# Turning the scan's x inputs on VectorE and through memory instead of on TensorE

## The diff under test

In the first seven groups the x inputs are no longer turned by TensorE. VectorE turns them in 32x32 blocks (`turn_x`), into the part of `u` where x stood before the convolution. GpSimd stores that to memory in two parts and loads each back in four (`move_x`), so that tokens stand on partitions in `yt`, which the turned y uses too. VectorE reads it from there in sixteen short operations (`xs_back`), which stand behind `bc_out` instead of behind `lo(q + 4, 1)`. The scan stands behind the second quad of x's unit instead of the first. ScalarE waits for the stores before it writes `u` again. The last group keeps TensorE's turns.

```diff
+            def move_x(g):
+                pool.wait_ge(x_turned, g + 1)
+                nc.gpsimd.tensor_tensor(vb[:, 1001:1002], half[:, 0:1], half[:, 1:2], ALU.add)
+                for tt in range(TT):
+                    pool.dma_start(xs_d[:, tt * BLK:(tt + 1) * BLK], u[:, tt * BLK:(tt + 1) * BLK]).then_inc(x_stored[tt], 16)
+                for tt in range(TT):
+                    pool.wait_ge(x_stored[tt], g * 16 + 16)
+                    nc.gpsimd.tensor_tensor(vb[:, 1002 + tt:1003 + tt], half[:, 0:1], half[:, 1:2], ALU.add)
+                    for a in range(4):
+                        pool.dma_start(yt[32 * a:32 * (a + 1), tt * BLK:(tt + 1) * BLK].rearrange("j (b e) -> j b e", b=4),
+                                       bass.AP(xs_d.tensor, tt * BLK + a * P, [[4 * L, 32], [32 * 4 * L, 4], [1, P]]))\
+                            .then_inc(x_moved[tt], 16)
...
-            with nc.gpsimd.Fori(0, GROUPS - 1) as i:
-                exponents(i + 1)
-                move_y(i)
+            move_x(0)
+            with nc.gpsimd.Fori(0, GROUPS - 2) as i:
+                next_exponents(i)
+                move_y(i)
+                move_x(i + 1)
+            next_exponents(GROUPS - 2)
+            move_y(GROUPS - 2)
...
                     hi(q + 8, land(2), 0)
+                    for tt in range(TT):
+                        act.wait_ge(x_stored[tt], g * 16)
                     half_low(q + 6, 1, u_xs[:, 0:2, :])
...
-                pe.wait_ge(te[1], t1_back(g) + 1)
+                pe.wait_ge(xdt_ready, g + 1)
...
-                    half_unit(q, range(4), lambda j: (quad(w_hi, j, 2 * NST), quad(w_lo, j, 2 * NST)), 0, {1: late(back_xs)})
+                    half_unit(q, range(4), lambda j: (quad(w_hi, j, 2 * NST), quad(w_lo, j, 2 * NST)), 0, {})
...
-                half_unit(q + 4, (0, 1), both_wide, 1, {0: late(scan)} if prev else {0: turn_other_rows})
+                half_unit(q + 4, (0, 1), both_wide, 1, {1: late(scan)} if prev else {0: turn_other_rows})
...
+            def turn_x(g):
+                dve.wait_ge(xc_ready, g + 1)
+                for k in range(4):
+                    ins = V.transpose(xct[:, k], xc[:, k, :].rearrange("p (t i) -> p t i", i=32))
+                ins.then_inc(x_turned, 1)
...
             def xs_back(g):
-                for tt in range(TT):
-                    V.tensor_tensor(heads(xdt[:, tt, :]), heads(T[tt][:, :]), by_head(dt[:, tt, :], g), ALU.mult)
-                    ins = V.tensor_tensor(heads(yg[:, tt, :]), heads(T[tt][:, :]), by_head(d_skip, g), ALU.mult)
+                def scaled(dst, tt, factor):
+                    for r in range(2):
+                        for s in range(2):
+                            ins = V.tensor_tensor(in_heads(dst[:, tt, :], r, s), x_rows[:, tt, r, s], by_pair(factor, g, r), ALU.mult)
+                    return ins
+                for tt in range(TT):
+                    dve.wait_ge(x_moved[tt], g * 64 + 64)
+                    ins = scaled(xdt, tt, dt[:, tt, :])
+                    if tt == 0:
+                        own(ins)
+                        V.tensor_tensor(heads(bd), heads(xdt[:, 0, :]), by_head(dte, g), ALU.mult).then_inc(bd_ready, 1)
+                ins.then_inc(xdt_ready, 1)
+                for tt in range(TT):
+                    ins = scaled(yg, tt, d_skip)
+                ins.then_inc(yg_made, 1)
...
                     lo(q + 4, j)
-                    if j == 1 and prev:
-                        xs_back(g - 1)
...
                 if prev:
                     bc_out(g)
+                    xs_back(g - 1)
                 lo(q + 8, 0)
...
                 lo_next(1)
+                if nxt:
+                    turn_x(g)
                 lo_next(2)
```

More of the change, by code:

```diff
@@ L183 @@
 T_PLAN = [("params0", (0, 0, 1, 0)), (N_X, (2,) * 4), ("params", (1, 1, 1, 0)),
-          ("dt", (0, 0, 1, 1)), ("ssd", (GROUPS + 1, 3 * GROUPS, GROUPS + 1, GROUPS + 1)), (N_H1, (1,) * 4),
+          ("dt", (0, 0, 1, 1)), ("ssd", (2, 2 * GROUPS + 1, GROUPS + 1, GROUPS + 1)), (N_H1, (1,) * 4),
           (N_MEM, (2,) * 4), ("xa", (5, 5, 3, 3)), (N_H2, (1,) * 4), ("up1", (FB,) * 4), (N_1, (1,) * 4), ("in2", IN2_TOTAL),
@@ L277, in program @@
         yt = big[:, 7168:8192]
+        x_rows = yt.rearrange("p (t r s k i) -> p t r s k i", t=TT, r=2, s=2, k=4)
+        xct = u[:, 0:1024].rearrange("p (t k i) -> p k t i", t=8, k=4)
         u_xs = u[:, 0:1024].rearrange(bank2, t=L)
@@ L352, in program @@
         x_d = nc.dram_tensor("x_d", (P, TT * D), F32, kind="Internal").ap()
+        xs_d = nc.dram_tensor("xs_d", (P, 4 * L), F32, kind="Internal").ap()
         line_d = nc.dram_tensor("line_d", (AH, BLK), F32, kind="Internal").ap()
@@ L382, in program @@
         bd_ready, yg_ready = sem("bd_ready"), sem("yg_ready")
+        x_turned, x_stored, x_moved, xdt_ready = sem("x_turned"), [sem(f"x_stored{a}") for a in range(TT)], [sem(f"x_moved{a}") for a in range(TT)], sem("xdt_ready")
+        yg_made = sem("yg_made")
         y_turned, y_moved, yt_free = sem("y_turned"), sem("y_moved"), sem("yt_free")
@@ L421, in as_tokens, with t1_off @@
             return a.rearrange("p (t a i) -> p t a i", a=4, t=TT)
-        def t0_back(g):
-            return g + (TB["ssd"][0] + 1)
         def t1_cb(g):
[L427 to L433, removed]
+            return g * 2 + TB["ssd"][1]
+        def t1_off(g, last=False):
+            return g * 2 + (TB["ssd"][1] + (2 if last else 1))
         def col(name, k):
@@ L735, in _, with next_exponents @@
             nc.gpsimd.tensor_tensor(idle[:, 14:15], half[:, 0:1], half[:, 1:2], ALU.add).then_inc(yt_free, 1)
+            def next_exponents(g):
+                pool.wait_ge(tf[3], g + (TB["ssd"][3] + 1))
+                nc.gpsimd.tensor_tensor(idle[:, 0:1], half[:, 0:1], half[:, 1:2], ALU.add)
+                exponents(g + 1)
             exponents(0)
-            with nc.gpsimd.Fori(0, GROUPS - 1) as i:
-                pool.wait_ge(tf[3], i + (TB["ssd"][3] + 1))
-                nc.gpsimd.tensor_tensor(idle[:, 0:1], half[:, 0:1], half[:, 1:2], ALU.add)
-                exponents(i + 1)
+            move_x(0)
+            with nc.gpsimd.Fori(0, GROUPS - 2) as i:
+                next_exponents(i)
                 move_y(i)
+                move_x(i + 1)
+            next_exponents(GROUPS - 2)
+            move_y(GROUPS - 2)
             inverse_root(N_Y)
@@ L1603, in cb_products, with back_last_xs @@
                 nc.tensor.matmul(T[1][:, L:L + P], bc[:, 0, P:2 * P], bc[:, 1, P:2 * P], start=True, stop=True).then_inc(tf[1], 1)
-            def back_xs(g):
-                pe.wait_ge(xc_ready, g + 1)
-                for tt in range(TT):
-                    bank_free(tt, (t0_back, t1_back)[tt](g))
+            def back_last_xs():
+                pe.wait_ge(xc_ready, GROUPS)
+                for tt, use in enumerate((tb[0] + 1, t1_cb(GROUPS - 1) + 1)):
+                    bank_free(tt, use)
                     for k in range(4):
@@ L1612, in back_xs, with off_diagonal @@
                     ins.then_inc(tf[tt], 1)
-            def off_diagonal(g):
+            def off_diagonal(g, last=False):
                 pe.wait_ge(bd_ready, g + 1)
-                bank_free(1, t1_off(g))
+                bank_free(1, t1_off(g, last))
                 nc.tensor.matmul(T[1][:, :], cb_off, bd, start=True, stop=True).then_inc(tf[1], 1)
@@ L1629, in diagonal, with scan @@
                     ins.then_inc(tf[2 + c], 1)
-            def scan(g):
-                off_diagonal(g)
+            def scan(g, last=False):
+                off_diagonal(g, last)
                 diagonal(g)
@@ L1670, in _ @@
             z_out = lambda: pe.wait_ge(proj_evac, E_Z + GROUPS - 1)
-            down("wout", [(0, (0, 1), lambda: pe.wait_ge(xs_joined[1], GROUPS), {1: lambda: back_xs(last)}),
-                          (0, (2,), z_out, {3: lambda: scan(last)}),
+            down("wout", [(0, (0, 1), lambda: pe.wait_ge(xs_joined[1], GROUPS), {1: back_last_xs}),
+                          (0, (2,), z_out, {3: lambda: scan(last, True)}),
                           (1, (0,), tile_one(0), {}),
@@ L2258, in decayed, with by_pair @@
                 ins.then_inc(m_ready, 1)
-            def xs_back(g):
-                for tt in range(TT):
-                    dve.wait_ge(tf[tt], (t0_back, t1_back)[tt](g) + 1)
-                for tt in range(TT):
+            def turn_x(g):
[3 more added lines that the diff above has]
+                ins.then_inc(x_turned, 1)
+            def by_pair(a, g, r):
+                return a[:, bass.ds(g * HPG, HPG)].rearrange("p (k r) -> p k r", r=2)[:, :, r].unsqueeze(2).broadcast_to([P, 4, 32])
@@ new lines, in in_heads @@
+            def in_heads(a, r, s):
+                return a.rearrange("p (k r s i) -> p r s k i", k=4, r=2, s=2)[:, r, s]
+            def xs_back(g):
+                def scaled(dst, tt, factor):
[3 more added lines that the diff above has]
+                    return ins
```

(30 more changed lines are left out.)

## The computation

```python
proj = h @ w_in
z, xbc, dt = jnp.split(proj, [SSD_D_INNER, SSD_D_INNER + SSD_CONV_DIM], axis=-1)
xbc = jax.nn.silu(_causal_dwconv(xbc, conv_w, conv_b)).astype(f32)
xs, bm, cm = jnp.split(xbc, [SSD_D_INNER, SSD_D_INNER + G * N], axis=-1)
...
xdt = xs * dt[..., None]
decay = jnp.exp(jnp.where(causal, a_cs[..., :, None] - a_cs[..., None, :], -jnp.inf))
cb = jnp.einsum('bclgn,bcsgn->bgcls', cm, bm)
y_diag = jnp.einsum('bgjcls,bcsgjp->bclgjp', cb[:, :, None] * decay, xdt)
...
y = y_diag + y_off + xs * d_skip.astype(f32).reshape(G, J)[:, :, None]
y = _rmsnorm(y * jax.nn.silu(z.astype(f32)), norm_g)
return y.astype(h.dtype) @ w_out
```

## Baseline

| | |
|---|---|
| median of 3 runs | 2646.73 us (2645.4 to 2646.84) |
| profiled execution, own time | 2646.47 us |
| span in the profile | 2644.8 us |
| TensorE matmul busy | 2627.6 us (99%), granted clock 0.999 |
| VectorE busy | 1800.3 us (68%) |
| ScalarE busy | 1325.3 us (50%) |
| GpSimd busy | 243.9 us (9%) |
| DMA | 508.13 MB, mean 192 GB/s |

### Profiler output for the unedited kernel

How to read it: one execution, slowest core, us unless ns; L and a number is a source line. 1 busy time by engine, 2 the same in 40 slices (tenths; PEclk the granted TensorE clock), 3 DMA queues, 4 the chain that set the end, 5 groups by cost and what they waited for, 6 DMA issues and landing times.

```text
span 2644.8 us, 38671 instructions
## 1 busy us (share of the span) xinstructions
PE 2627.6 (99%) x14178; PEld 2245.1 (85%) x14178; DVE 1800.3 (68%) x2273; ACT 1325.3 (50%) x1655; POOL 243.9 (9%) x289
## 2 busy tenths in 40 slices
PE   9999999999999999999999999999999999999998
PEld 8888888888888888888888888888888888888887
DVE  6988888855767676767644576765566767676444
ACT  6555554544766555554544464444465454544443
POOL 2433333300000000000000010210000000000000
PEclk9999999999999999999999999999999999999999
DMA  8666666575455555555555475455555555555552
GB/s 248 197 196 217 210 203 213 196 265 194 144 178 188 191 188 192 184 191 185 211 196 191 165 238 183 149 172 202 180 176 190 190 190 190 190 190 208 192 196 103
DMA packets 257451, 508.13 MB, mean 192 GB/s; under 512 B 17190, under 2 KB 113674, under 8 KB 237152
## 3 DMA queue, kind: packets, MB, share of 16 engines
q1 hardware_dynamic: 248880, 476.81, 53.7%
q0 software_dynamic: 8256, 29.75, 3.2%
q10 hardware_dynamic: 240, 0.56, 0.1%
HBM read 499.12 MB, written 4.28 MB: 190 GB/s over the span
## 4 chain that ended last, share of the span: by engine, by line
PE 96%; DVE 2%; ACT 1%; issue 1%; DMA 0%; POOL 0%; SPq 0%; POOLq 0%; ACTq 0%; DVEq 0%
PE PB L1396 14%; PE T L1396 14%; PE T L1755 12%; PE PB L1755 11%; PE PB L1589 10%; PE T L1758 6%; PE PB L1758 6%; PE PB L1592 5%; PE PB L1341 4%; PE PB L1343 4%; PE PB L1342 4%; PE T L1627 1%; PE T L1688 1%; DVE hT L2022 1%; DVE w_lo L1993 0%
## 5 line engine op out<-in xcount | busy, mean ns | idle before, releaser
L1993 DVE TENSOR_TENSOR w_lo<-raw,w_hi 128x2048 fp32r<-128x2048 f32 (+3 forms) x468 | 1046.6, 2243 | 554.2 <-ACT w_hi L839 552.4
L839 ACT ACTIVATE w_hi<-raw 128x2048 fp32r<-128x2048 f32 (+3 forms) x468 | 868.8, 1858 | 872.1 <-PE T L1396 383.7
L1755 PE MATMUL T<-hT,w_hi 128*128 128x512 f32 x1408 | 489.7, 391 | 0.0
L1755 PE MATMUL PB<-hT,w_hi 128*128 128x512 f32 x1280 | 444.6, 391 | 0.0
L1758 PE MATMUL T<-hT,w_lo 128*128 128x256 f32 x1408 | 394.3, 280 | 0.0
L1589 PE MATMUL PB<-hT,w_hi 128*128 128x512 f32 x1184 | 376.1, 399 | 0.0
L1758 PE MATMUL PB<-hT,w_lo 128*128 128x256 f32 x1280 | 358.4, 280 | 0.0
L1755 PEld LDWEIGHTS T<-hT,w_hi 128*128 128x128 f32 x1408 | 263.4, 187 | 58.0
L1396 PE MATMUL PB<-w_hi,hT 128*128 128x512 f32 x1120 | 304.6, 390 | 1.5 <-DVE w_lo L1993 1.5
L1396 PE MATMUL T<-w_hi,hT 128*128 128x512 f32 x1120 | 302.6, 391 | 0.0
L1755 PEld LDWEIGHTS PB<-hT,w_hi 128*128 128x128 f32 x1280 | 239.4, 187 | 52.5
(11 more groups left out here) (324 smaller groups left out, 2547.1 us busy)
## 6 DMA issues: line engine op xcount, KB each, us to landing
raw<-in_ffn_w_up_dram SPq DMA_DIRECT2D x88, 1024.0 KB, 5.0
raw<-in_w_up_dram SPq DMA_DIRECT2D x88, 1024.0 KB, 5.1
raw<-in_ssd_w_in_dram SPq DMA_DIRECT2D x64, 1024.0 KB, 5.4
raw<-in_ffn_w_down_dram SPq DMA_DIRECT2D x44, 1024.0 KB, 4.8
raw<-in_w_down_dram SPq DMA_DIRECT2D x44, 1024.0 KB, 4.8
raw<-in_w_in_dram SPq DMA_DIRECT2D x40, 1024.0 KB, 5.1
raw<-in_ssd_w_out_dram SPq DMA_DIRECT2D x32, 1024.0 KB, 4.9
raw<-in_ssd_w_in_dram SPq DMA_DIRECT2D x64, 256.0 KB, 3.8
```

The lines of the kernel that those rows point to most:

```text
L839: nc.scalar.activation(dst, src, ACT.Copy).then_inc(hi_ready, 1)
L1755: ins = nc.tensor.matmul(banks[f][:, :], wh[:, c, s], both, start=(k == 0), stop=False)
L1993: V.tensor_tensor(dst, src, h.bitcast(F32), ALU.subtract).then_inc(lo_ready, 1)
```

## Timing with the edit

Slower: a run takes 0.57% more time than it did.

| | before | after |
|---|---|---|
| median | 2646.28 us (5 runs, 2645.4 to 2646.84) | 2660.73 us (5 runs, 2659.2 to 2665.16) |
| ratio | | 1.0057, 95% interval 1.0045 to 1.0069 |
| span in the profile | 2644.8 us | 2657.6 us |
| TensorE matmul busy | 2627.6 us | 2624.0 us |
| VectorE busy | 1800.3 us | 1818.2 us |

A forecast was written before the change was run, and what follows sets the result against it. The prediction took TensorE, busy for all 59.07 us of a group, to bound the stage. It summed 2646.7 - 7.3 (turns removed) + 2 (waits) = 2641.4, taken as 2641 us, range 2638 to 2653.

The forecast's parts named there:

- TensorE bounds the stage, and VectorE's total, with 2 to 2.5 us more per group, does not bind: Per group: TensorE busy for all 59.07 us; VectorE's added 2 to 2.5 us fits in its 7.7 us idle.
- The turns on TensorE are worth 7.3 us: TensorE's turns of x: all 64 cost 8.3 us, so removing 56 in seven of eight groups saves 7.3 us.
- Part of the later scan's shift is absorbed, leaving 0.2 to 0.4 us of wait per group and 2 us in all: VectorE's work behind the scan: idle time and earlier joining absorb part of its delay; TensorE waits 2 us in all.
- The shift: Delay of VectorE's work behind the scan: up to 3.5 us, a quad (about 5.6 us) net of scan length and turns.
- the 1.0 us of slack: Between the B and C SiLU's end (360.51) and TensorE's products (361.50): 1 us, which the saving itself eats.
- The strongest way to the other side: Taps keep the whole shift, or x lands late: seven groups wait 2.5 us each, net +10 us, 2657 us; slower overall 0.19.
- x's trip lands just in time: Store and load of x through memory: some 17 us available, DMA engines busy 91% there, expected to land just in time.

## Review

### Why the prediction was wrong

The prediction was 2641 us, range 2638 to 2653, and the kernel took 2660.73.

**Main cause.** Moving the scan one weight quad later put GpSimd's exponents (its load, subtraction and minimum for the next group's decays), which start at the scan's end, on TensorE's path. GpSimd's wide minimum holds VectorE's B and C taps until it is nearly done (one tap 3.63 us beside it, 0.47 us alone), ScalarE's SiLU waits for the taps, and TensorE for the SiLU. With the later scan as the only edit the kernel took 2658.74 us against 2646.33. With the minimum cut from 2048 elements to 8 (the decays are left out of the computation), the later scan alone took 2645.49, and the whole change took 2639.3: the loss was gone. The short minimum in the kernel before gave 2645.50 us against 2645.99, a ratio of 0.9998 with 1 inside its interval. It takes both, the late scan and the wide minimum, to open the wait.

**TensorE bounds the stage, and VectorE's total, with 2 to 2.5 us more per group, does not bind.** Right. VectorE's busy time grew by 17.9 us, holds included. With the short minimum, which takes most of the holds away, it is 1776.2 us with the later scan alone and 1792.9 with the whole change: 16.7 us, 2.4 in each of seven groups, against a forecast of 2 to 2.5; the four turns took 0.40 us each and a short piece 0.28 us. Once the minimum's hold was off, TensorE waited nowhere at the B and C products.

**The turns on TensorE are worth 7.3 us.** Nearly right. With the short minimum on both sides and the scan later on both, taking the turns off is worth 2645.5 - 2639.3 = 6.2 us, about 0.9 us a group. The 130 ns per turn read from busy time was a little more than the turns took from the time.

**Part of the later scan's shift is absorbed, leaving 0.2 to 0.4 us of wait per group and 2 us in all.** This is the step that failed. Set against the changed kernel with the short minimum, whose groups follow each other in 58.97 us (297.86 - 238.89), the changed kernel needs 60.99 (309.64 - 248.65), both taken from one group's B and C products to the next: 2.0 us per group, not 0.3. Summed over the two traces, from 2637.9 to 2657.6 us, the loss of 19.7 us is 1.9 up to the first scan, 4.0 from there to the second, 9.5 over the next five groups, 2.7 from the last scan among the groups to the last B and C products, and 1.6 behind those, where TensorE ran at half clock.

The working counted VectorE's own durations, and took the 6.29 us of the taps as their length. They were 2.9 us of work and 3.4 of hold, and the hold was tied to the scan's end through GpSimd, which the prediction did not name. That could be read before the run: in the kernel before, GpSimd's minimum ended at 359.24 us and the taps at 359.84.

The shift was mis-sized too. The prediction put it at 3.5 us, one quad less the scan's own length and the turns. But the scan's length moves with the scan and the turns stand ahead of it: TensorE's own way from the scan's start to the B and C products, the wait left out, fell from 25.3 to 19.9 us, so by 5.4. VectorE absorbed most of that, as the prediction hoped: its taps began 17.3 us after the scan's start before the change and 12.6 after it, 4.7 less. GpSimd's minimum ended 23.0 us after the scan's start and then 20.4, only 2.7 less, and the taps could not end before it had let go. The SiLU therefore ended 3.3 us earlier after the scan's start (24.3 and 21.0), the 1.0 us of slack was used up, and 1.1 of the 5.4 were left; 1.26 us is the wait recorded in this group, and four of the others have 1.7. The slack was also read in a good group: over the seven groups of the kernel before, the time from the SiLU's end to the products is 0.1 to 1.1 us, and 0.2 or less in the first and the last.

**The strongest way to the other side was 2.5 us of wait per group, 2657 us.** The right kind of event (the taps late, TensorE waiting at B and C) and nearly the right size of 2 us, with too small a chance and outside the stated range. Its reason, that the taps keep the whole shift of VectorE's chain, lacked GpSimd. The half clock and the longer waits of the first group (3.56 us) and the last (2.49) were not in it. In those two GpSimd's subtraction began 7.9 and 7.1 us after the scan's end, behind the landing of its load, and in the others 5.6 to 6.1; why the load came later there stays open. In the first it isn't x's trip, for without the trip the subtraction began 7.8 us after the scan's end.

**x's trip lands just in time.** Held in the later groups, where no wait for it is seen. Without the store and the load the kernel took 2657.73 us, so the trip isn't the cause of the main loss; whether the 3.0 us between the medians are its price is not settled, as the intervals overlap. The weight loads of this stage did get slower beside it, 7.4 us from issue to landing instead of 5.4 (5.3 in the changed kernel without the trip), and only the first group shows a wait of TensorE at the scan (1.4 us), which is gone without the trip.

**What taking the turns off gave.** Nothing that can be seen in the total: with the scan later, the kernel that keeps the turns took 2658.74 us, and the whole change 2660.73. It did come out in the groups between: from the second scan to the seventh the trace with the turns takes 308.2 us and that of the whole change 304.4, 3.8 us less. The turns stand ahead of the scan, and the wait depends on the way behind it, so the wait doesn't eat them. The ends of the stage did: the whole change was 2.2 us later at the second scan, after the first group's longer wait, and lost 2.5 us more behind the seventh, with the last group's longer wait and the half clock.

### What to carry to other kernels

Before a consumer is moved later in the order, list what starts at its end, on engines off the critical path too, and measure the way from there to the next point that the bounding engine needs. Where six equal pieces take 6 us together and one takes 0.47 us elsewhere, look for a hold by another engine: here the hold was a term of its own, with its own start, and it could fall on another operation of the same engine as well. A part of a change that is there only to make room for another (here the later scan, since x came later) has a price that should be measured alone, by one edit to the kernel before.

### What the runs showed of the hardware

- VectorE operations with both inputs in SBUF were held by GpSimd operations that read SBUF, and held them in turn. A scalar_tensor_tensor on 128x254 took 3.63 us beside GpSimd's 5.59 us tensor_scalar, and 2.11 us beside its tensor_tensor; the median is 0.48 us. The two GpSimd tensor_tensors of one shape, one after the other, took 1.89 and 3.94 us, the second beside VectorE's 2.60 us remainder (2.29 alone), which ended 1.8 us before it. The Trainium skill, in "SBUF — State Buffer", section "SBUF: two separate sides", describes an exclusive lock between the two engines, for VectorE operations with two inputs in SBUF as well (against a GpSimd operation that reads SBUF), kept for the whole instruction. The subtraction and the remainder agree with it. For the minimum the trace agrees that they exclude each other, but not that the loser is blocked to the recorded end: the held tap ended at 367.94, the taps behind it took 0.47 us each, and GpSimd's minimum is recorded till 369.39, though spans on GpSimd are rough.
- TensorE's granted clock fell to its lower level behind some waits of a few microseconds. In the changed kernel TensorE waited 2.49 us in the last group, and the granted clock, 1.00 before, fell from 2.4 to 1.2 GHz; the matmuls behind came every 0.43 us instead of 0.23. Windows of that stretch:

```profile
490.00:494.00 4.00, 1.51 (x8) 0.95 0.06 12
494.00:498.00 4.00, 4.00 (x13) 0.62 0.75 197
498.00:502.00 4.00, 4.00 (x20) 1.00 1.01 354
```

  The way from there to the next turn of x took 21.4 us against 19.7 with the short minimum. A wait of 3.56 us in the first group of the same execution showed no such fall, the granted clock behind it being 1.00. With the scan put back behind the first quad, a wait of 1.89 us was followed by a granted clock of 0.57 and 0.58 in one group, and the same wait in four others was not. So a wait's price isn't only its length, and isn't the same each time.
